# Reordering ScalarE's copies, squares and next-weight split around a head's block joins, with four projection units moved ahead of a wait

## What was changed

ScalarE's end of `phase_a`: copy 14 stands before the nine squares. ScalarE's `joins`: copy 15 stands between the two `take_join32`, gate tanh 4 after both; copy 16 between gate tanhs 6 and 7; the second rate's Tanh, Exp and Square follow the last `take_join64` directly, and `high_w(0)` and copy 17 come after them. DVE: `low_w(0)` moves behind `rg_piece("u", 1)`, between the two pairs of convolution taps of the next k. PE: u120 to u123 are issued before the wait of `q32`, and the later units are dealt out anew.

```diff
@@ PE, joins
                 pe.wait_ge(oz_made.sem, oz_made.prev(b, 4))
-                q32(0, b, 120, 2)
-                q32(1, b, 122, 1)
+                project(120, 4, b - 1)
+                q32(0, b, 124, 1)
+                q32(1, b, 125, 1)
                 later_gate(3, b)
-                join32(0, b, 123, 2)
-                join32(1, b, 125, 1)
+                join32(0, b, 126, 2)
+                join32(1, b, 128, 1)
                 later_gate(4, b)
-                project(126, 2, b - 1)
+                project(129, 2, b - 1)
                 later_gate(5, b)
-                q64(0, b, 128, 2)
+                q64(0, b, 131, 2)
                 later_gate(6, b)
-                q64(1, b, 130, 1)
-                join64(0, b, 131, 2)
+                q64(1, b, 133, 1)
+                join64(0, b, 134, 2)
                 later_gate(7, b)
-                join64(1, b, 133, 1)
+                join64(1, b, 136, 1)
                 later_gate(8, b)
-                project(134, 6, b - 1)
-                project(140, 4, b - 1)
+                project(137, 7, b - 1)
                 later_gate(9, b)
@@ ScalarE, end of phase_a
                 first_decay(b)
+                take_projection(14, b)
                 ...
                         act.activation(q_squares[:, P * c1:P * c1 + P], banks[2 + n][:, P * i:P * i + P], ACT.Square,
                                        accum_out=hcc["ssq"][:, c1:c1 + 1]).then_inc(turn_taken.sem, 1)
-                take_projection(14, b)
@@ ScalarE, joins
                 take_join32(0)
+                take_projection(15, b - 1)
+                take_join32(1)
                 take_gate(4, b)
-                take_join32(1)
-                take_projection(15, b - 1)
                 take_gate(5, b)
                 act.wait_ge(Z_placed.sem, Z_placed.at(b, 8))
                 take_gate(6, b)
+                take_projection(16, b - 1)
                 take_gate(7, b)
                 take_join64(0)
                 take_gate(8, b)
                 take_join64(1)
-                if not last:
-                    high_w(0, w_loaded[0].at(b, 1) * 16)
-                take_projection(16, b - 1)
                 act.wait_ge(rg_scanned.sem, rg_scanned.at(b, 2))
                 act.wait_ge(gate_tanh.sem, gate_tanh.at(b, 9))
                 act.activation(RB, late_rate, ACT.Tanh, ...)
-                take_projection(17, b - 1)
                 act.wait_ge(rg_t_made.sem, rg_t_made.at(b, 4))
                 act.activation(late_rate, late_rate, ACT.Exp, ...)
                 act.wait_ge(rg_t_made.sem, rg_t_made.at(b, 5))
                 act.activation(RC, late_rate, ACT.Square).then_inc(rg_t_made.sem, 1)
+                if not last:
+                    high_w(0, w_loaded[0].at(b, 1) * 16)
+                take_projection(17, b - 1)
@@ DVE, joins
                 if not last:
-                    low_w(0, w_lo_made.at(b, 1))
                     dve.wait_ge(proj_taken.sem, proj_taken.prev(b, 9))
                     conv(0, k_conv, b + 1, 0)
                     conv(0, k_conv, b + 1, 1)
                 rg_piece("u", 1, b)
                 if not last:
+                    low_w(0, w_lo_made.at(b, 1))
                     conv(0, k_conv, b + 1, 2)
                     conv(0, k_conv, b + 1, 3)
```

## The program it belongs to

```python
proj = h @ w_in                                   # q, k, v, z, beta, a, rx, gate
q, k, v = split(silu(short_conv(proj[..., :3*D_DN], conv_w)));  q, k = l2norm(q), l2norm(k)
# DeltaNet, per head, direction and chunk of tokens
tmat = strict_lower((k*beta) @ k.T * decay) + eye
sol  = triangular_solve(tmat, [v*beta, k*beta*exp(g)]);   # then a scan over chunks with state S
o    = rmsnorm(o_f + flip(o_b), norm_w) * silu(z)
# RG-LRU, per head and direction
r, i = sigmoid(x @ w_r + b_r), sigmoid(x @ w_i + b_i)
a    = exp(-8 * r * softplus(-lam));  bx = sqrt(1 - a*a) * (i * x)
y    = (scan(a, bx)_f + scan(a, bx)_b) * silu(gate)
out  = x + gate_mod * rmsnorm(concat([o, y]) @ w_out, post_w)
```

## Where the time went without the edit

| | us |
|---|---|
| median of three runs | 1494.38 |
| lowest and highest | 1490.34, 1500.11 |
| the profiled execution | 1499.8 |
| its span, first to last instruction | 1498.0 |
| PE busy | 1356.2 |
| DVE busy | 984.7 |
| ScalarE busy | 732.6 |

### Its profile

How to read it: one execution, slowest core, us unless ns; L and a number is a source line. 1 busy time by engine, 2 the same in 40 slices (tenths; PEclk the granted TensorE clock), 3 DMA queues, 4 the chain that set the end, 5 groups by cost and what they waited for, 6 DMA issues and landing times.

```text
span 1498.0 us, 24413 instructions
## 1 busy us (share of the span) xinstructions
PE 1356.2 (91%) x8774; PEld 1192.5 (80%) x8774; DVE 984.7 (66%) x2029; ACT 732.6 (49%) x1727; POOL 125.4 (8%) x137
## 2 busy tenths in 40 slices
PE   6899899998998899989989998999899857699997
PEld 3599778986997799789878987997799734488886
DVE  4774756984897689668857884896589626722222
ACT  3635446654655474556546654755474625411111
POOL 3001000010000001000100010000001000212211
PEclk9999979998998999799989988997899978699999
DMA  8221111021012102101111121011102080433440
GB/s 319 72 75 37 29 51 40 23 70 50 23 31 62 57 15 74 51 25 29 60 56 34 29 65 50 23 49 45 56 15 75 5 341 32 140 99 91 126 125 29
DMA packets 95192, 100.31 MB, mean 67 GB/s; under 512 B 4293, under 2 KB 81350, under 8 KB 94058
## 3 DMA queue, kind: packets, MB, share of 16 engines
q1 hardware_dynamic: 92138, 88.38, 19.0%
q0 software_dynamic: 2944, 10.49, 1.8%
HBM read 83.55 MB, written 15.30 MB: 66 GB/s over the span
## 4 chain that ended last, share of the span: by engine, by line
PE 77%; ACT 8%; DVE 6%; issue 5%; DMA 2%; SPq 0%; ACTq 0%; DVEq 0%
PE bank L736 14%; PE bank L738 13%; PE bank L737 13%; PE bank L1067 13%; PE bank L947 4%; PE bank L868 2%; PE bank L1029 2%; PE bank L999 2%; PE bank L1004 2%; PE bank L1015 2%; PE bank L1037 2%; PE bank L927 1%; PE bank L939 1%; PE bank L847 1%; ACT arena L1284 1%
## 5 line engine op out<-in xcount | busy, mean ns | idle before, releaser
L736 PE MATMUL bank<-hT_hi,w_hi 128*128 128x384 f32 (+1 forms) x1224 | 473.2, 387 | 52.0 <-ACT arena L1162 36.1
L738 PE MATMUL bank<-hT_hi,w_lo 128*128 128x384 f32 (+1 forms) x1224 | 430.7, 352 | 0.0
L737 PE MATMUL bank<-hT_lo,w_hi 128*128 128x384 f32 (+1 forms) x1224 | 430.6, 352 | 0.0
L736 PEld LDWEIGHTS bank<-hT_hi,w_hi 128*128 128x128 f32 x1224 | 243.9, 199 | 73.8 <-issue 31.3
L737 PEld LDWEIGHTS bank<-hT_lo,w_hi 128*128 128x128 f32 x1224 | 244.9, 200 | 8.1 <-issue 3.6
L738 PEld LDWEIGHTS bank<-hT_hi,w_lo 128*128 128x128 f32 x1224 | 243.3, 199 | 0.0
L1358 ACT ACTIVATE arena<-bank,arena 128x128 f32<-128x128 f32 x272 | 78.0, 368 | 142.8 <-PE bank L1015 142.8
L1581 DVE SCALAR_TENSOR_TENSOR arena<-arena 128x1154 f32<-128x1154 f32 x96 | 136.1, 1417 | 5.8 <-DVE arena L1581 3.3
L1067 PE MATMUL bank<-wo_hi,ot_hi 128*128 128x512 f32 x288 | 115.1, 400 | 17.3 <-DVE ot_lo L1906 13.4
L1067 PE MATMUL bank<-wo_lo,ot_hi 128*128 128x512 f32 x288 | 114.4, 397 | 0.0
L1067 PE MATMUL bank<-wo_hi,ot_lo 128*128 128x512 f32 x288 | 114.1, 396 | 0.0
(11 more groups left out here) (234 smaller groups left out, 2265.6 us busy)
## 6 DMA issues: line engine op xcount, KB each, us to landing
w_raw<-w_in SPq DMA_DIRECT2D x51, 512.0 KB, 4.0
arena<-scr_G SPq DMA_DIRECT2D x16, 576.0 KB, 4.6
ot<-scr_o SPq DMA_DIRECT2D x9, 1024.0 KB, 6.5
arena<-x_sample SPq DMA_DIRECT2D x16, 512.0 KB, 7.5
arena<-ada_w SPq DMA_DIRECT2D x8, 1024.0 KB, 17.3
wo<-w_out SPq DMA_DIRECT2D x4, 2048.0 KB, 22.8
scr_o<-arena POOLq DMA_DIRECT2D x8, 576.0 KB, 3.1
scr_o<-arena POOLq DMA_DIRECT2D x8, 512.0 KB, 3.0
```

Source lines behind the costliest of these rows:

```text
L736: pe.matmul(out, w_hi[:, slot, k], hT_hi[:, k, cols], start=first, stop=False)
L737: pe.matmul(out, w_hi[:, slot, k], hT_lo[:, k, cols], start=False, stop=False)
L738: return pe.matmul(out, w_lo[:, slot, k], hT_hi[:, k, cols], start=False, stop=last)
```

## A guess before measuring

PE, busy 91%, was taken to lose time by idling and low clock in joins and each head's first scan step. Saving 4.7 us a head, 33 over seven, gave about 1462 us, range 1446 to 1482 (own range 1456 to 1468).

## Timing with the edit

New time over old: 0.968, so faster.

The changed kernel takes 1446.1 us, median of eight runs (1444.1 to 1451.0), beside 1493.8 us for the kernel before (eight runs, 1490.3 to 1500.1): ratio 0.968, 95% interval 0.966 to 0.970. That is 48 us less. I had forecast 33 less, 1462, with 1446 to 1482 as the range: the direction and the places were right, the size stands at the range's lower end, near rival (a).

What follows compares the result with a forecast made beforehand.

Steps and rivals of the forecast that it cites:

- rival (a): Clock doesn't fall, or falls once briefly: low time 0 to 3.4 us a head, 1443 to 1452 us in all; chance 0.14.
- The sum's formula: u120 to gate 10, per head: length = 28.6 us work + idle + 0.384 x low time; 36.3 us forecast against 40.79.
- Copy 14: First idle stretch of joins: PE waits for the last square, 2.94 us instead of 3.15 mean; 1.7 us gained in all heads.
- Units in a row: Behind the first idle stretch, u120 to u124 run on end; low clock there taken as 3.4 us, before 7 to 18.
- Copy 15, u128: At u128 PE newly stands 1.98 us in every head for copy 15, behind the first join32 copies; nothing more lost behind it.
- second fall of 3.4 us: Behind the new stall at u128, the clock was counted to fall again, for 3.4 us at 1.2 GHz.
- Copy 16: At u136 the 1.95 us wait goes, hidden by join64(0) and gate 7; without that cover 0.54 us.
- Rate and weights: At the head's end gate 10's 3.47 us wait goes, but the next u0 newly stands 3.1 us for low_w.
- The fifth that was held against it: Argument against the brief-fall rival: even in the best stretch before, a fifth of PE's time went at low clock.
- (b): Clock falls at u128, stays low through q64 and join64: low time 14 to 17 us a head, 1481 to 1489; chance 0.19.
- (c): Slower: PE doesn't regain its clock before u0; with 25 us low time a head, +16 us, 1510; chance 0.07.
- (d): low_w hides after all, so another 3.1 us a head would go at u0: 1440 us; chance 0.04.

Runs made afterwards that it cites:

- units spread: The changed kernel with its units before join32 dealt out between the small products as in the kernel before: 1472.3 us, ratio 0.988 to the kernel before.
- rate at once, in before: The kernel before with only Exp and Square of the second rate directly after its Tanh, copy 17 after them: 1459.8 us, ratio 0.978.
- units in a row, in before: The kernel before with PE's part alone, u120 to u123 ahead of the transposes' wait and later units dealt anew: 1456.7 us, ratio 0.977.
- six moves: Changed kernel; copy 15 before join32 takes, u120-u123 before squares' wait, weights early, u128 behind gate 4, copy 17 before Square, four units before gate 10: 1389.8 us.
- the weights early: The changed kernel with high_w(0) behind gate tanh 5 and low_w(0) behind the last copies of the diagonal blocks: 1443.1 us, ratio 0.968 to the kernel before.

## Review

### Why the prediction was right, and where its size was off

That the measured 1446.1 us lie within the stated range is luck: the range ends at 1446, and four of the eight runs lie below it. The forecast's own 1456 to 1468 missed. What was right is the mechanism, except for one fall of the clock that was counted and didn't come, and one that came and wasn't counted.

The sum's formula held within 5 us. Busy time of the seven heads less 0.384 us for each us at the low clock should be one number, whatever the order. The low time here is summed from the trace's stretches at 0.5, since PEclk has only two digits:

| kernel | length | busy | idle | PEclk | low time | busy - 0.384 x low |
|---|---|---|---|---|---|---|
| before | 981.9 | 915.0 | 66.9 | 0.93 | 146.8 | 859 |
| changed | 932.3 | 872.3 | 60.0 | 0.97 | 48.2 | 854 |
| units spread | 961.9 | 899.9 | 62.0 | 0.94 | 116.1 | 855 |
| rate at once, in before | 944.7 | 894.4 | 50.3 | 0.95 | 99.0 | 856 |
| units in a row, in before | 945.1 | 877.3 | 67.9 | 0.97 | 58.0 | 855 |
| six moves | 882.4 | 855.0 | 27.4 | 1.00 | 0 | 855 |

The last row, with no low time at all, is a measurement of the work by itself. The other six kernels give 852 to 857.

- **Copy 14.** Right: PE waits for the squares, 2.90 us in all heads (2.94). The squares stood behind the waiting copy, in the order written, and putting the copy back shortens the stretch to 2.33.
- **Units in a row.** Right in mechanism and size: 3.0 us at the low clock behind u120. Spreading the units costs about 16 us with the idle time held.
- **Copy 15, u128.** The stall was sized right (1.95 for 1.98). The fall of the clock behind it was the wrong step: "I count a second fall of 3.4 us". In the changed kernel it came in none of eight heads. This is 1.3 us a head, 9 of the 15 us by which the forecast was short. I had taken one fall behind one idle stretch of that length for a rule. In the trace of the kernel before, the clock fell behind the 1.95 us at u136 in six of the seven heads and not in head 5, so the exception stood there (timeline, then window):

```profile
919.14 0.44 PE L736 MATMUL bank<-hT_hi,w_hi 128*128 128x384 f32 x1 [1.95 <-ACT arena L1162]
```

```profile
919.10:922.50 3.40, 3.36 (x19) 3.36 (x20) 2.88 (x3) 1.23 (x1) 0.00 (x0) 1.00 0.00 0
```

- **Copy 16.** Right, no wait at u136.
- **Rate and weights.** Right: `low_w` took the place of the rate, 3.12 for 3.1 us.
- **What the sum left out.** It priced the 3.1 us at u0 as idleness alone, but the clock fell there: 1.1 us a head are low between u0 and gate 10. With 3.1 behind u120 and none at u128 this makes 4.2 us of low time in the stretch for the 6.8 of the sum, 1.0 us less; the other 0.4 of the 1.4 us by which the stretch came out shorter (34.9 for 36.3) is work a little under 28.6. The rest of a head, from gate 10 on, was taken as unchanged. It became about 1 us shorter: 7.1 us a head in all, of which 5.9 lie in the stretch to gate 10 and 0.25 in the first idle stretch. The low clock that followed gate 10 before now begins at u0, ahead of gate 10, and by the trace's clock 28.8 us of low time behind gate 10 became 16.1 in seven heads: 4.9 us of the 6 or 7 that this is.
- **Rivals.** (a) came nearest: 1446 lies in its 1443 to 1452, with 4.2 us of low time a stretch for its 3.4 at most. The fifth that was held against it is a quarter, 10.1 of 38.8 us. (b) and (c) fell, as the clock stayed at 1.00 through u128; (d) fell by the 3.1 us wait.

What stays open is what decides whether the clock falls behind an idle stretch of 2 to 3 us. Length and place don't by themselves. I made no kernel that shifts a head in time and changes nothing else.

### What to carry to other kernels

Before pricing a reordering, fit PE's busy time against the granted clock over stretches with equal work; the slope tells what waits cost twice, once as idleness and once as slow matmuls behind it. After a wait that can't be removed, put large products in an unbroken row and keep small ones for later. And when a wait is taken away by changing the order on an in-order engine, list what now stands last there: two of the three waits left here were made by the change, and one moved copy removed one of them.

### What was not expected of the hardware

- The same idle stretch of 1.95 us before u128 was followed by the low clock in none of eight heads of the changed kernel, in three with copy 14 moved back and in five with the weights early. A gain of 4.2 us of idle time was cancelled by it, and half of one of 8.7.
- In the changed kernel the falls repeat at the same two places of each head, u120 and u0, and the seven heads have nearly one length, 932.28 / 7 = 133.2 us, where before they differed (u120 to gate 10 alone took 38.8 to 42.1 us).
- Low clock gave back more than waiting did. With all idle stretches at 1.1 us and less none of it was left in the seven heads: 882 us for 982, 60 of the difference in busy time and 39 in idle time.
